# Masked scores and v of a chunked mLSTM mixer in two float16 parts: three float16 products in place of one float32 product

**Profile.** One profiled execution on the slowest core, in us unless ns is written; L12 is line 12 of the kernel. 1 busy time (PEld: TensorE's weight loads), 2 busy tenths in 40 slices (PEclk: granted clock), 3 DMA queues, 4 the chain that ended last, 5 costly groups with the idle time before them and its releaser, 6 DMA issues.

```text
span 700.5 us, 12879 instructions
## 1 busy us (share of the span) xinstructions
PE 662.4 (95%) x5160; PEld 472.8 (67%) x5160; DVE 458.2 (65%) x830; ACT 337.4 (48%) x584; POOL 87.2 (12%) x125
## 2 busy tenths in 40 slices
PE   7999999999999799999979999999999979999985
PEld 4778878788788445546347888888888943553533
DVE  7748567385664577666688584866848447667654
ACT  5574344543452444536465645434456254462642
POOL 5040120111212000000030501112020300000000
PEclk9999999999999799999999999999999999999998
DMA  8457839577350099999662487593945109999921
GB/s 321 155 179 266 335 112 394 185 264 224 116 180 1 11 396 409 408 409 409 241 211 83 160 324 308 187 408 119 342 148 174 69 15 398 409 409 409 408 115 61
DMA packets 48303, 171.13 MB, mean 244 GB/s; under 512 B 5488, under 2 KB 6768, under 8 KB 48240
## 3 DMA queue, kind: packets, MB, share of 16 engines
q1 hardware_dynamic: 48240, 170.26, 64.8%
HBM read 169.19 MB, written 1.05 MB: 243 GB/s over the span
## 4 chain that ended last, share of the span: by engine, by line
PE 86%; DVE 8%; ACT 3%; issue 1%; DMA 1%; SPq 0%; DVEq 0%; ACTq 0%
PE acc L1608 16%; PE acc L1825 16%; PE acc L1610 16%; PE acc L1609 16%; PE num L1681 3%; PE num L1809 3%; PE num L1939 3%; DVE raw L1102 3%; PE acc L1809 1%; PE b_s L1751 1%; ACT norm_buf L829 1%; DVE w_lo L1042 1%; PE misc L1652 1%; PE b_t L1751 1%; PE b_s L1930 1%
## 5 line engine op out<-in xcount | busy, mean ns | idle before, releaser
L1608 PE MATMUL acc<-x_parts,w_hi 128*128 128x272 f16 (+2 forms) x872 | 241.7, 277 | 1.7 <-DVE v_flat L1269 1.7
L1610 PE MATMUL acc<-x_parts,w_lo 128*128 128x272 f16 (+2 forms) x872 | 241.4, 277 | 0.0
L1609 PE MATMUL acc<-x_parts,w_hi 128*128 128x272 f16 (+2 forms) x872 | 241.4, 277 | 0.0
L1042 DVE SCALAR_TENSOR_TENSOR w_lo<-raw,w_hi 128x1024 f16<-128x1024 f32 x125 | 152.7, 1226 | 41.2 <-ACT w_hi L746 41.1
L746 ACT ACTIVATE w_hi<-raw 128x1024 f16<-128x1024 f32 x125 | 127.3, 1050 | 34.9 <-DMA raw<-dense_w 34.8
L1825 PE MATMUL acc<-m_raw,x_parts 128*64 128x512 f32 x512 | 113.8, 596 | 1.7 <-issue 1.7
L1608 PEld LDWEIGHTS acc<-x_parts,w_hi 128*128 128x128 f16 x872 | 85.2, 98 | 23.0 <-issue 7.0
L1610 PEld LDWEIGHTS acc<-x_parts,w_lo 128*128 128x128 f16 x872 | 85.4, 98 | 13.6
L1609 PEld LDWEIGHTS acc<-x_parts,w_hi 128*128 128x128 f16 x872 | 85.4, 98 | 13.0
L1825 PEld LDWEIGHTS acc<-m_raw,x_parts 128*64 128x64 f32 x512 | 36.5, 137 | 66.6 <-issue 65.8
L1102 DVE SCALAR_TENSOR_TENSOR raw<-raw,norm_buf 128x1024 f16<-128x1024 f32 x32 | 37.7, 1220 | 4.7 <-ACT norm_buf L829 4.7
(11 more groups left out here) (270 smaller groups left out, 957.6 us busy)
## 6 DMA issues: line engine op xcount, KB each, us to landing
m_raw<-moe_w SPq DMA_DIRECT2D x160, 512.0 KB, 10.2
raw<-dense_w SPq DMA_DIRECT2D x125, 512.0 KB, 4.9
raw<-moe_w SPq DMA_DIRECT2D x32, 512.0 KB, 15.3
m_raw<-dense_w SPq DMA_DIRECT2D x3, 512.0 KB, 9.4
h_t<-h_in SPq DMA_DIRECT2D x4, 272.0 KB, 6.0
out_t<-norm_buf SPq DMA_DIRECT2D x8, 128.0 KB, 2.0
prm_all<-params SPq DMA_DIRECT2D x2, 146.5 KB, 4.8
fin_gain<-norm_final SPq DMA_DIRECT2D x1, 4.0 KB, 4.7
```

The costliest lines, as they stand in the source:

```text
L1042: dve.scalar_tensor_tensor(lo, raw_at(l, n), W_SCALE, hi, ALU.mult, ALU.subtract).then_inc(lo_done, 1)
L1608: pe.matmul(dst, hi, rhi, start=first, stop=False)
L1609: pe.matmul(dst, hi, rlo, start=False, stop=False)
L1610: return pe.matmul(dst, lo, rhi, start=False, stop=last)
```

**Old kernel.**

| | before |
|---|---|
| median of 3 executions | 702.17 us |
| the profiled execution's own time | 702.21 us |
| its span in the trace | 700.5 us |
| granted TensorE clock, mean | 0.985 |
| TensorE matmul busy | 662.4 us, 95% |
| VectorE busy | 458.2 us, 65% |
| ScalarE busy | 337.4 us, 48% |
| TensorE's share of the chain that ended last | 86% |
| DMA | 171.13 MB, mean 244 GB/s |

**Computes.**

```python
T = 16 + 256; HEADS = 4; DQK = 128; DV = 256
s = jnp.einsum('bhtd,bhsd->bhts', qc, kc) * dmat      # masked and decayed scores
num = jnp.einsum('bhts,bhsv->bhtv', s, vc) + ...
den = jnp.sum(s, axis=-1) + ...
h = num / jnp.maximum(jnp.abs(den), jnp.exp(-m_t))[..., None]
...
hm = hm * lax.rsqrt(jnp.mean(hm * hm, axis=-1, keepdims=True) + EPS)
```

**Modification.** The masked scores and v are each scaled by 8 and kept as two float16 parts (the value rounded, and what is left of it), and the product becomes `hi*hi + hi*lo + lo*hi`, three float16 matmuls into the same PSUM region. ScalarE writes `v_hi` where it wrote v, and then, when VectorE has masked the scores in place in PSUM, `s_hi` in three pieces. VectorE computes `v_lo` and, in three pieces, `s_lo`. TensorE waits for `s_lo` and `v_lo`. The scale of 64 is taken out where `num` is squared, where the denominator is copied, and in the factor of the head's output. The setup has one more memset.

```diff
-        v_n = sb("v_n", [P, TT, DV + 1])
-        s_w = sb("s_w", [P, TT, T])
+        v_parts = sb("v_parts", [P, 2, TT, DV + 2], F16)
+        s_parts = sb("s_parts", [P, 2, TT, T], F16)
...
                         act.wait_ge(v_turned, hd + 1)
-                        act.activation(v_n[:, :, 0:DV], num[:, :, 0:DV], ACT.Copy).then_inc(v_n_ready, 1)
+                        act.activation(v_hi[:, :, 0:DV], num[:, :, 0:DV], ACT.Copy, scale=V_SCALE).then_inc(v_n_ready, 1)
+                        act.wait_ge(s_w_ready, (hd + 1) * TT)
+                        for s in range(TT):
+                            (queries, at), keys = causal(l, s), slice(0, T_SIZE[s])
+                            act.activation(s_hi[keys, s, queries], b_s[keys, at], ACT.Copy).then_inc(s_hi_ready, 1)
...
-                                dve.scalar_tensor_tensor(s_w[keys, s, queries], b_s[keys, at], P ** -0.5,
+                                dve.scalar_tensor_tensor(b_s[keys, at], b_s[keys, at], S_SCALE * P ** -0.5,
                                                          decay[keys, h, at], ALU.mult, ALU.mult)\
                                    .then_inc(s_w_ready, 1)
+                            dve.wait_ge(v_n_ready, hd + 1)
+                            dve.scalar_tensor_tensor(v_lo[:, :, 0:DV], num[:, :, 0:DV], V_SCALE, v_hi[:, :, 0:DV],
+                                                     ALU.mult, ALU.subtract).then_inc(v_lo_ready, 1)
+                            dve.wait_ge(s_hi_ready, (hd + 1) * TT)
+                            for s in range(TT):
+                                (queries, at), keys = causal(l, s), slice(0, T_SIZE[s])
+                                dve.tensor_tensor(s_lo[keys, s, queries], b_s[keys, at], s_hi[keys, s, queries],
+                                                  ALU.subtract).then_inc(s_lo_ready, 1)
...
-                            pe.wait_ge(s_w_ready, (hd + 1) * TT)
-                            pe.wait_ge(v_n_ready, hd + 1)
+                            pe.wait_ge(s_lo_ready, (hd + 1) * TT)
+                            pe.wait_ge(v_lo_ready, hd + 1)
                             for t, (at, n) in enumerate(zip(*Q_TILES[l])):
                                 key_blocks = [s for s in range(TT) if T_START[s] < at + n]
                                 for s in key_blocks:
-                                    mm = pe.matmul(num[0:n, t, 0:DV + 1], s_w[0:T_SIZE[s], s, at:at + n],
-                                                   v_n[0:T_SIZE[s], s, :], start=(s == 0), stop=(s == key_blocks[-1]))
+                                    keys, queries = slice(0, T_SIZE[s]), slice(at, at + n)
+                                    mm = three(num[0:n, t, 0:DV + 1], s_hi[keys, s, queries], s_lo[keys, s, queries],
+                                               v_hi[keys, s, 0:DV + 1], v_lo[keys, s, 0:DV + 1],
+                                               s == 0, s == key_blocks[-1])
                             mm.then_inc(num_ready, 1)
```

More of the change, by code:

```diff
@@ L73 @@
 X_SCALE = 8.0
+S_SCALE = 8.0
+V_SCALE = 8.0
+NUM_UNSCALE = 1.0 / (S_SCALE * V_SCALE)
 PIECES = [(0, 0, 512), (1, 512, 896), (1, 896, D)]
@@ L284, in build @@
         hm = v_flat[:, :].rearrange("p (t d) -> p t d", t=TT)
-        v_n = sb("v_n", [P, TT, DV + 1])
-        s_w = sb("s_w", [P, TT, T])
+        v_parts = sb("v_parts", [P, 2, TT, DV + 2], F16)
+        v_hi, v_lo = v_parts[:, 0, :, :], v_parts[:, 1, :, :]
+        s_parts = sb("s_parts", [P, 2, TT, T], F16)
+        s_hi, s_lo = s_parts[:, 0, :, :], s_parts[:, 1, :, :]
         sig_m = sb("sig_m", [P, 2, T])
@@ L438, in build @@
         s_w_ready = sem("s_w_ready")
+        s_hi_ready = sem("s_hi_ready")
+        s_lo_ready = sem("s_lo_ready")
+        v_lo_ready = sem("v_lo_ready")
         num_ready = sem("num_ready")
@@ L520, in build @@
         PARTS_DONE = 6
-        N_PADDED = 10 + ROUNDS + 1
+        N_PADDED = 11 + ROUNDS + 1
         def spill_wait(eng, it, step):
@@ L792, in head @@
                         for t in range(q_tiles):
-                            act.activation(hm[:, t, :], num[:, t, 0:DV], ACT.Square,
+                            act.activation(hm[:, t, :], num[:, t, 0:DV], ACT.Square, scale=NUM_UNSCALE,
                                            accum_out=ssq[:, t:t + 1]).then_inc(ssq_ready, 1)
-                        act.activation(den[:, 0:q_tiles], num[:, 0:q_tiles, DV], ACT.Copy).then_inc(ssq_ready, 1)
+                        act.activation(den[:, 0:q_tiles], num[:, 0:q_tiles, DV], ACT.Copy,
+                                       scale=NUM_UNSCALE).then_inc(ssq_ready, 1)
                     if i == CB0:
@@ L1018, in _ @@
             dve.memset(opened[0:1, 0:1], 0.0).then_inc(spill_step, OPEN)
-            init = Chain(dve, padded, 0, 10)
+            init = Chain(dve, padded, 0, 11)
             init.step(dve.memset(gate_hi[:, :, :], 0.0))
             init.step(dve.memset(gate_lo[:, :, :], 0.0))
-            init.step(dve.memset(s_w[:, :, :], 0.0))
-            init.step(dve.memset(v_n[:, :, DV:DV + 1], 1.0))
+            init.step(dve.memset(s_parts[:, :, :, :], 0.0))
+            init.step(dve.memset(v_hi[:, :, DV:DV + 1], V_SCALE))
+            init.step(dve.memset(v_lo[:, :, DV:DV + 1], 0.0))
             init.step(dve.memset(u[:, :, 0:CONV_K - 1], 0.0))
@@ L1381, in _ @@
                             dve.wait_ge(pow_ready, hd + 1)
-                            dve.tensor_tensor(stat_of(5), stat_of(1), stat_of(4), ALU.mult)\
+                            dve.scalar_tensor_tensor(stat_of(5), stat_of(1), NUM_UNSCALE, stat_of(4), ALU.mult, ALU.mult)\
                                .then_inc(f_ready, 1)
```

**Forecast.** The prediction took TensorE's chain to set the end: 6.2 us saved by shorter products plus up to 0.8 us from the change of type, 7.0 us at most. It predicted 695.4 us, range 693.8 to 698.2 us.

**After the run.** The edit saved 0.67% of the run time.

The changed kernel takes 697.15 us (median of 6, 693.78 to 697.79) beside 701.57 us before (median of 6, 701.05 to 702.21): a ratio of 0.9933, with a 95% interval of 0.9914 to 0.9952. That is faster by 4.4 us, 0.7% of the time; the interval goes from 3.4 to 6.0 us. The prediction was 695.4 us, with 693.8 to 698.2 as its range.

A forecast was written before the change was run, and what follows sets the result against it.

The forecast's parts named there:

- just in time in the first head and with room elsewhere: Split work ahead of the product: done at 45.07 us against a 45.42 us start in the first head; others have one tile more.
- VectorE's piece for v's low part: In the first head, computing v's low part, 768 columns, was put at no more than 1.28 us, beside ScalarE's work.
- ScalarE's three copies: ScalarE's three pieces of the scores' high part, priced like the three masking pieces at 0.72 us each.
- the predicted 2.0 us of split work: First head, from v and masked scores ready to low parts done: 1.28 plus 0.72 us, from 43.07 to 45.07 us.
- The saving per head: Shorter product on TensorE's chain: 0.84 us per head in layer 0 and 0.72 in layer 1, 6.2 us over all heads.
- The price of one: One float16 matmul of 257 columns in the product: about 0.109 us, from 0.116 us for 272 columns between two starts.
- The term for the change of type: First float16 matmul behind each float32 product: its extra 0.1 us or so should go, 0.8 us for eight heads.
- the experts' stage: Stage after the heads: starts earlier by the whole saving, as its weights load ahead and its buffers come free with it.
- The upper sum of 7.0 us: Most the change could save on TensorE's chain: 6.2 us from shorter products plus 0.8 us from the change of type.

**Why the prediction was right, and which terms of its sum were off.**

**The main cause.** The kernel is faster because TensorE's product of the masked scores and v is shorter and lies on the path that sets the end. A head's product went from 2.81 to 2.17 us in layer 0 and from 2.36 to 1.75 us in layer 1, 4.96 us over eight heads. The median fell by 4.4 us, from 701.57 to 697.15 us. With two of the three float16 products left out, the product pieces fell to 0.85 and 0.66 us and the two mixers' stretches by another 9.7 us: what is taken from this product comes off the path in full. The Trainium skill, "FP8 and Floating Point Precision", section "TensorE Precision Notes", says that a true float32 product takes four passes through the array. The trace agrees in size: the two records of each float32 matmul started 0.22 us apart (45.42, 45.63, 45.85, 46.07 us in the first head), 0.43 us for a matmul, 3.9 times the 0.111 us of a float16 one on as many columns, where the split needs three.

**The split is free.** The prediction said that the added work of ScalarE and VectorE would be done just in time in the first head and with room elsewhere. That held. The low parts ended 0.7 us ahead of the product in layer 0's first head, and 0.2 us ahead in layer 1's first head, the tightest of all, which the prediction had not looked at. With the whole split work left out, the distances on the chain did not move (130.88 and 122.61 us in the two layers, 130.87 and 122.61 with it). With the low parts computed twice, TensorE waited 2.5 us in the two first heads together, nowhere else, and the kernel took 2.05 us more. VectorE's piece for v's low part was bounded at 1.28 us and took 0.96; ScalarE's three copies were priced at 0.72 us and took 0.62. That layer 1's first head was in time owes something to luck: v and its masked scores were ready at 389.20 us, and with the predicted 2.0 us of split work the low parts would have ended at 391.20 us, behind the product's start at 391.04 us; the work took 1.61 us.

**The saving per head was mis-sized.** The prediction took a product of 18 matmuls at 0.109 us, 1.97 us, and one of 15, 1.64 us. They took 2.17 and 1.75 us. The price of one was nearly right (0.111 us). What was missing are pauses of 0.1 us, two in layer 0 and one in layer 1, where the matmuls go from weights of 128 rows and 128 columns to 16 columns or 16 rows. The price had been read inside a weight tile, where the shape never changes. The float32 product had these pauses too: in its first head the records start 0.22 us apart and 0.30 us where the weights change to 16 columns (46.51 to 46.81 us) and to 16 rows (47.48 to 47.78 us). So they stayed, and the prediction's sum let them go. With the 16-row block widened to 128 rows, the pause inside layer 1's product went away (1.76 to 1.66 us), and one of the two in layer 0 (2.17 to 2.09 us). The Trainium skill, "TensorEngine Tiling (Array Packing)", section "Key Properties", says that a change of the tiling mode drains TensorE. Pauses of 0.1 us at each change of shape would fit that, if blocks of 16 rows or columns run in another mode; no run here shows the mode.

**The term for the change of type does not exist.** The prediction added up to 0.8 us, since the first float16 matmul behind the float32 product stood with 0.22 us and should have fallen to 0.12. It stayed at 0.22 us behind a float16 product. With the product's last block widened to 128 rows it fell to 0.11 us in layer 1: it was the return from 16 rows to 128. The trace of the kernel before had the answer. In the chain, behind the float32 turn of the head's output, which ends on a 16-row block in layer 0 and has full blocks only in layer 1:

```profile
59.99 0.53 PE b_t L1946 x3
60.52 0.22 PE acc L1608
...
449.20 0.22 PE b_t L1946 x2
449.42 0.11 PE acc L1608
```

The same types follow each other both times; in layer 0 the last turned block has 16 rows, in layer 1 it has 128.

**From the chain to the median.** The products save 5.0 us; the medians of two comparisons showed 4.4 us (3.4 to 6.0 by the interval) and 3.5 us (2.1 to 4.4). In the traces all the rest lies outside the stretches from a layer's first product to its last, where TensorE was granted half its clock for some microseconds and where the first weights landed at different times. Such a stretch in the first 16 us cost 1.4 us: from ScalarE's first weight conversion to the first product it took 38.20 us in the kernel before and 36.79 us in the changed kernel, but 38.19 us in a second trace of the changed kernel, which had that stretch as well. One at 350 us, between the layers, cost 1.4 to 1.7 us, and at the same clock both kernels take the same time there (214.48 us in the kernel before, 214.39 us with the split work left out). So the experts' stage did start earlier by the saving, as the prediction said, and lost nothing but clock. Four traces of the kernel before and seven of changed kernels show both stretches in both kernels, but not equally often: the first in 4 of 4 and 2 of 7, the second in 1 of 4 and 6 of 7. The trace of the changed kernel from the comparison with 3.5 us has the one at 350 us. As no trace of the kernel before is from that comparison, this is the likely reason for 3.5 us in place of 5.0 and not a shown one. Whether the changed kernel meets that stretch more often because it arrives there earlier was not settled.

**The range.** The time predicted, 695.4 us, was 1.8 us too low. The upper sum of 7.0 us was 2.0 us above the chain's 5.0: 1.2 us are the pauses and 0.8 us the change of type. The medians showed 0.6 us less than the chain. On the other side the kernel before, taken at 702.17 us from three executions, came to 701.57 us with three more, which by luck took 0.6 us off the error. The range of 693.8 to 698.2 us held the result.

**What to carry to other kernels.**

A float32 product on a TensorE-bound path was worth splitting into three float16 ones here (0.33 us in place of 0.43 us for a matmul of 257 columns). The same should hold elsewhere if the other engines have the split done before the product starts; find the head or tile with the shortest way between the two, in every layer, and sum there. Price a group of small matmuls by rows with the same changes of shape, not by the distance inside a uniform run, and group or pad the odd blocks if zeros cost nothing: padding 16 rows to 128 left the number of moved columns as it was and removed both pauses of each head in layer 1, and one of three in layer 0. Compare the stretches of the chain that the edit touches before reading a difference of 1 us between medians.

**What the runs showed of the hardware.**

- Going from weights of 128 by 128 to 128 by 16, from there to 16 by 16, from 128 by 128 to 16 by 128, or back from a 16-row block, put 0.1 us on TensorE's chain each time (0.20 to 0.22 us in place of 0.11 us). Inside the float32 product the starts of two records lay 0.30 us apart there in place of 0.22 us.
- The change from float32 to float16 matmuls of the same shape put nothing on the chain (0.11 us for the first one).
- A float16 matmul of 257 moving columns took 0.11 us for 16 or for 128 rows of weights, a float32 one with 128 by 128 weights 0.43 us.
- The granted clock fell to half at places that differed between executions of one kernel: between 8 and 16 us in 6 of 11 traces, where it cost 1.4 us, and between 340 and 380 us in 7 of 11, where it cost 1.4 to 1.7 us by the traces that agree in the clock elsewhere. All 11 had a further stretch between 216 and 240 us. Four traces of one unchanged kernel spanned 699.6 to 701.8 us.
